# One more level of additions on VectorE ahead of the LayerNorm sums on TensorE

### Which function is being tuned?

```python
def layer_norm(x, g, b):
    mu = jnp.mean(xf, axis=-1, keepdims=True)
    var = jnp.mean(jnp.square(xf - mu), axis=-1, keepdims=True)
    return (xf - mu) * lax.rsqrt(var + LN_EPS) * g + b

h = layer_norm(x, ln_in_g, ln_in_b)                     # "n_" in the kernel
z = h @ w_in                                            # D=1024 -> 1536
y = concat([rms_norm(s5(z)), rms_norm(rglru(z))])
h = layer_norm(ALPHA * h + y @ w_mix_out, ln1)          # "x_", first of the two
mem_n = layer_norm(mem, mem_ln)                         # "m_", once
h = layer_norm(ALPHA * h + cross_attention(h, mem_n), ln2)   # "x_", second
h = layer_norm(ALPHA * h + relu(h @ W1)**2 @ W2, ln3)   # "y_", D_FF=4096
```

### What was edited?

VectorE adds the sums of two rows once more, in place. That is one more 128x512 bf16 addition behind each half of the values and behind each half of the squares, four for each LayerNorm. TensorE then takes 2 rows of values and 2 of squares, 4 matmuls in place of 8, and waits for each row by itself. This happens in three of the LayerNorm groups (n once, x twice, y once in every chunk); the one over the memory keeps its 4 and 8 rows. Each new addition reads what the instruction ahead of it on the same engine wrote, so it waits for that one's semaphore. `dve_norm`, `act_square_pairs` and the order strings stay as they are.

```diff
-    def stats(f, bm, bq, xb, nxb, px, sq, sem, nsq, ps):
-        for i in range(4):
-            if i * px % 4 == 0:
-                PE.wait_ge(S[f + "xb"], nxb - px + 1 + i * px // 4)
-            ins = PE.matmul(bm[:], ones_ln[:], xb[:, i, :], start=i == 0, stop=i == 3)
-        ins.then_inc(S[f + "pm"], 1)
-        for i, row in enumerate(sq):
-            if i * ps % len(sq) == 0:
-                PE.wait_ge(S[f + sem], nsq - ps + 1 + i * ps // len(sq))
-            ins = PE.matmul(bq[:], ones_ln[:], row, start=i == 0, stop=i == len(sq) - 1)
-        ins.then_inc(S[f + "pq"], 1)
+    def stats(f, bm, bq, rows, squares):
+        for out, addends, done in ((bm, rows, "pm"), (bq, squares, "pq")):
+            for i, (row, sem, value) in enumerate(addends):
+                PE.wait_ge(S[f + sem], value)
+                ins = PE.matmul(out[:], ones_ln[:], row, start=i == 0, stop=i == len(addends) - 1)
+            ins.then_inc(S[f + done], 1)
+
+    def fours(f, k, rows, squares):
+        return ([(row, "x4", 2 * k + i + 1) for i, row in enumerate(rows)],
+                [(row, "s4", 2 * k + i + 1) for i, row in enumerate(squares)])
...
-        stats("n_", bm, bq, n_xb, 2 * (n + 1), 2, [n_sq[:, i, :] for i in PAIRED], "s2", 2 * (n + 1), 2)
+        stats("n_", bm, bq, *fours("n_", n, (n_xb[:, 0, :], n_xb[:, 2, :]), (n_sq[:, 0, :], n_sq[:, 4, :])))
...
-        stats("x_", bm, bq, ba if k % 2 else E, 4 * (k + 1), 4, [bb[:, i, :] for i in PAIRED], "s2", 2 * (k + 1), 2)
+        pairs = ba if k % 2 else E
+        stats("x_", bm, bq, *fours("x_", k, (pairs[:, 0, :], pairs[:, 2, :]), (bb[:, 0, :], bb[:, 4, :])))
...
-        stats("y_", bm, bq, yxb, 4 * (n + 1), 4, [ysq[:, i, :] for i in (0, 2, 1, 3)], "s2", 2 * (n + 1), 2)
+        stats("y_", bm, bq, *fours("y_", n, (yxb[:, 0, :], yxb[:, 2, :]), (ysq[:, 0, :], ysq[:, 1, :])))
...
+    def dve_four(f, sem, a, b, *made):
+        DVE.wait_ge(*made)
+        DVE.tensor_tensor(out=a, in0=a, in1=b, op=ALU.add).then_inc(S[f + sem], 1)
+
+    def dve_four_squares(f, sq, h, seen, at=None):
+        at = 4 * h if at is None else at
+        rows, out = sq[:, 4 * h:4 * h + 4, :], sq[:, at:at + 4, :][:, 0:4:2, :]
         DVE.wait_ge(S[f + "sq"], seen)
-        DVE.tensor_tensor(out=rows[:, 0:4:2, :] if out is None else out, in0=rows[:, 0:4:2, :], in1=rows[:, 1:4:2, :],
-                          op=ALU.add).then_inc(S[f + "s2"], 1)
+        pairs = dve_own.mark(DVE.tensor_tensor(out=out, in0=rows[:, 0:4:2, :], in1=rows[:, 1:4:2, :], op=ALU.add))
+        dve_four(f, "s4", sq[:, at, :], sq[:, at + 2, :], *pairs)
...
         DVE.tensor_tensor(out=n_xb[:, 0:2], in0=xt[:, 0:4:2, :], in1=xt[:, 1:4:2, :], op=ALU.add).then_inc(S["n_xb"], 1)
+        dve_four("n_", "x4", n_xb[:, 0, :], n_xb[:, 1, :], S["n_xb"], 2 * n + 1)
...
+                if m % 4 == 3:
+                    dve_four("x_", "x4", pairs[:, m // 2 - 1, :], pairs[:, m // 2, :], S["x_xb"], 8 * n + 4 * i + m // 2 + 1)
                 yield
                 if m >= 5:
-                    dve_pair_squares("x_", bb, m // 2 - 2, 8 * n + 4 * i + 2 * (m // 2 - 1))
+                    dve_four_squares("x_", bb, m // 2 - 2, 8 * n + 4 * i + 2 * (m // 2 - 1))
...
+                        if m % 4 == 3:
+                            dve_four("y_", "x4", yxb[:, m // 2 - 1, :], yxb[:, m // 2, :], S["y_xb"], 4 * n + m // 2 + 1)
...
-        dve_pair_squares("y_", ysq, 1, 4 * n + 4, ysq[:, 1:4:2, :])
+        dve_four_squares("y_", ysq, 1, 4 * n + 4, 1)
```

More of the change, by code:

```diff
@@ L23 @@
 PI = math.pi
-PAIRED = (0, 2, 4, 6)
 VC = {}
@@ L452, in pe_m @@
         held["mm"], held["mq"] = bm, bq
-        stats("m_", bm, bq, m_xb, 1, 1, [m_sq[:, i, :] for i in range(8)], "sq", 2, 2)
+        stats("m_", bm, bq, [(m_xb[:, i, :], "xb", 1) for i in range(4)],
+              [(m_sq[:, i, :], "sq", 1 + i // 4) for i in range(8)])
         yield
@@ L988, in dve_norm @@
         yield
-    def dve_pair_squares(f, sq, h, seen, out=None):
+    def dve_four(f, sem, a, b, *made):
[4 more added lines that the diff above has]
+        rows, out = sq[:, 4 * h:4 * h + 4, :], sq[:, at:at + 4, :][:, 0:4:2, :]
         DVE.wait_ge(S[f + "sq"], seen)
-        rows = sq[:, 4 * h:4 * h + 4, :]
-        DVE.tensor_tensor(out=rows[:, 0:4:2, :] if out is None else out, in0=rows[:, 0:4:2, :], in1=rows[:, 1:4:2, :],
-                          op=ALU.add).then_inc(S[f + "s2"], 1)
+        pairs = dve_own.mark(DVE.tensor_tensor(out=out, in0=rows[:, 0:4:2, :], in1=rows[:, 1:4:2, :], op=ALU.add))
+        dve_four(f, "s4", sq[:, at, :], sq[:, at + 2, :], *pairs)
     def dve_conv(n, t):
@@ L1099, in dve_f @@
         DVE.tensor_tensor(out=n_xb[:, 2:4], in0=xt[:, 4:8:2, :], in1=xt[:, 5:8:2, :], op=ALU.add).then_inc(S["n_xb"], 1)
+        dve_four("n_", "x4", n_xb[:, 2, :], n_xb[:, 3, :], S["n_xb"], 2 * n + 2)
         yield
-        dve_pair_squares("n_", n_sq, 0, 2 * n + 1)
+        dve_four_squares("n_", n_sq, 0, 2 * n + 1)
         yield
-        dve_pair_squares("n_", n_sq, 1, 2 * n + 2)
+        dve_four_squares("n_", n_sq, 1, 2 * n + 2)
         yield
@@ L1258, in dve_y @@
                                                  op1=ALU.add).then_inc(S["y_xb"], 1)
+                        if m % 4 == 3:
+                            dve_four("y_", "x4", yxb[:, m // 2 - 1, :], yxb[:, m // 2, :], S["y_xb"], 4 * n + m // 2 + 1)
                 yield
                 if hf and m == 5:
-                    dve_pair_squares("y_", ysq, 0, 4 * n + 2)
+                    dve_four_squares("y_", ysq, 0, 4 * n + 2)
                     yield
-        dve_pair_squares("y_", ysq, 1, 4 * n + 4, ysq[:, 1:4:2, :])
+        dve_four_squares("y_", ysq, 1, 4 * n + 4, 1)
         yield
@@ L1379, in act_mean @@
         if mean is y_mean:
-            ACT.wait_ge(S["y_s2"], 2 * k + 2)
+            ACT.wait_ge(S["y_s4"], 2 * k + 2)
         ACT.activation(mean[:], bm[:], AF.Copy).then_inc(S[f + "mean"], 1)
```

### What did one profiled run look like?

One profiled execution on the slowest core, in us unless ns is written; L12 is line 12 of the kernel. 1 busy time (PEld: TensorE's weight loads), 2 busy tenths in 40 slices (PEclk: granted clock), 3 DMA queues, 4 the chain that ended last, 5 costly groups with the idle time before them and its releaser, 6 DMA issues.

```text
span 1882.7 us, 29927 instructions; the slowest of 8 cores (1851.2 to 1882.7 us)
## 1 busy us (share of the span) xinstructions
PE 1706.4 (91%) x9212; PEld 805.8 (43%) x9212; DVE 1453.2 (77%) x2550; ACT 1074.1 (57%) x1743; POOL 158.7 (8%) x293
## 2 busy tenths in 40 slices
PE   0988797759999999999999999999899999999895
PEld 0743333324444444444445444444344444444342
DVE  6787768926779889877898798978798889886634
ACT  6666565615653758465774577456827575655422
POOL 0012001020100101010011001100101001100000
PEclk9787778889999999999999999999999999999998
DMA  8688887999866846764577457753756457633541
GB/s 176 200 215 140 229 250 198 233 213 222 245 194 235 275 151 213 263 218 165 193 230 252 167 202 255 248 190 135 263 210 219 154 205 252 220 136 133 173 144 64
DMA packets 84665, 380.38 MB, mean 202 GB/s; under 512 B 10272, under 2 KB 22816, under 8 KB 50080
## 3 DMA queue, kind: packets, MB, share of 16 engines
q1 hardware_dynamic: 71328, 336.78, 52.5%
q0 software_dynamic: 13184, 41.70, 12.9%
HBM read 330.99 MB, written 70.25 MB: 213 GB/s over the span
## 4 chain that ended last, share of the span: by engine, by line
PE 61%; DVE 17%; issue 8%; DMA 6%; ACT 5%; POOL 2%; DVEq 0%; ACTq 0%; SPq 0%; POOLq 0%
PE bank L513 21%; PE bank L707 13%; PE bank L685 4%; PE bank L495 4%; PE bank L496 4%; PE bank L642 3%; DMA U<-UG 2%; PE bank L461 2%; POOL U L1636 2%; DVE ffb L1239 2%; DMA ring<-bf_glu 1%; PE bank L435 1%; PE bank L560 1%; DVE R__63_105 L1031 1%; DVE R L973 1%
## 5 line engine op out<-in xcount | busy, mean ns | idle before, releaser
L513 PE MATMUL bank<-h2b,ring 128*128 128x512 bf16 x1920 | 425.2, 381 | 0.7 <-DVE B__62_104 L1022 0.5
L707 PE MATMUL bank<-ffb,ring 128*128 128x512 bf16 x1536 | 339.9, 379 | 2.5 <-DMA ring<-w_ff2a 1.6
L513 PEld LDWEIGHTS bank<-h2b,ring 128*128 128x128 bf16 x1920 | 187.3, 98 | 226.9 <-issue 6.1
L1575 ACT ACTIVATE rl<-bank 128x512 f32<-128x512 f32 x256 | 148.2, 592 | 202.1 <-PE bank L513 131.7
L707 PEld LDWEIGHTS bank<-ffb,ring 128*128 128x128 bf16 x1536 | 149.4, 98 | 181.1 <-issue 3.5
L1239 DVE TENSOR_TENSOR ffb<-rl 128x512 bf16<-128x512 f32 x256 | 169.2, 688 | 56.9 <-ACT rl L1575 53.6
L1524 ACT ACTIVATE bb<-R,avec 128x512 bf16<-128x512 f32 x128 | 85.3, 713 | 122.3 <-DVE R L1179 122.2
L513 PE MATMUL bank<-hb,ring 128*128 128x512 bf16 x640 | 144.0, 385 | 0.0
L1179 DVE SCALAR_TENSOR_TENSOR R<-R,avec,bank 128x512 f32<-128x512 f32 x128 | 92.5, 745 | 53.9 <-PE bank L513 20.0
L1636 POOL DMA_DIRECT2D U<-UG x128 | 69.4, 552 | 662.5 <-ACT UG L1472 659.8
L1642 POOL DMA_DIRECT2D UG<-U x128 | 69.7, 554 | 412.6 <-ACT U L1448 410.9
(11 more groups left out here) (283 smaller groups left out, 3021.6 us busy)
## 6 DMA issues: line engine op xcount, KB each, us to landing
ring<-bf_ff1a SPq DMA_DIRECT2D x28, 1024.0 KB, 6.5
ring<-bf_ff2a SPq DMA_DIRECT2D x28, 1024.0 KB, 6.9
ring<-bf_ff1b SPq DMA_DIRECT2D x28, 1024.0 KB, 6.5
ring<-bf_ff2b SPq DMA_DIRECT2D x28, 1024.0 KB, 4.9
ring<-sc_c SPq DMA_DIRECT2D x28, 896.0 KB, 7.2
ring<-bf_in SPq DMA_DIRECT2D x21, 1024.0 KB, 6.3
xt<-xT SPq DMA_DIRECT2D x16, 1024.0 KB, 8.5
sc_z<-xt SPq DMA_DIRECT2D x8, 2048.0 KB, 7.8
```

The lines of the kernel that those rows point to most:

```text
L513: ins = PE.matmul(b[:], w[:, m % 4, kt, :], rhs(kt), start=kt == 0, stop=kt == 7)
L707: ins = PE.matmul(b[:], w[:, m % 2, kt, :], ffb[:, kt, :], start=kt == 0, stop=kt == 15)
L1575: ACT.activation(rl[m % 2][:], held["f1", n, hf, m][:], AF.Relu).then_inc(S["relu"], 1)
```

### How fast was the old version?

| | |
|---|---|
| median of 3 runs | 1873.19 us |
| the profiled execution | 1883.74 us, span of its slowest core 1882.7 us |
| spans of the 8 cores | 1851.2 to 1882.7 us |
| TensorE (PE) busy | 1706.4 us, 91% of the span, 9212 matmuls |
| VectorE (DVE) busy | 1453.2 us, 77%, 2550 instructions |
| ScalarE (ACT) busy | 1074.1 us, 57%, 1743 instructions |
| chain of work that ended last | PE 61%, DVE 17%, issue 8%, DMA 6%, ACT 5%, POOL 2% |

### What was predicted before the run?

TensorE was taken to set the pace in mid-run, with VectorE close but under it. About 17 us or somewhat more gained, against 12 us of additions and later waits, was netted to 5 to 10 us: 1866 us, range 1845 to 1886 us.

### Faster or slower?

The kernel now needs 1.6% more time.

The changed kernel took 1903.85 us (median; 1873.61 before on the same chip), a ratio of 1.0155 with a 95% interval of 1.0119 to 1.0191: about 30 us slower, within 2%. In some executions of any of these kernels the cores of one die show a lower granted clock and the time is some per cent longer; ratios and comparisons here leave those executions out. The profiled execution took 1902.7 us, and its cores spanned 1886.8 to 1901.6 us.

The account below looks back on a forecast made before the run.

Parts of the forecast that it names:

- The amounts: Whole run: 128 matmuls of 0.215 us, 27.5 us, leave TensorE; 128 additions with waiting, 73 us, join VectorE.
- The step that failed first: VectorE's added 73 us costs its full length only where VectorE is on the chain, 17%: 12 us.
- The second step that failed: Matmuls removed at the LayerNorm sums pay where TensorE is on the chain, 61% of 27.5 us: 17 us, somewhat more.
- The waits at the sums: At the LayerNorm sums the last matmul waits some 0.5 us later, counting only where TensorE has nothing else queued.
- The way to the other side that was named: Later releases of banks and feed-forward activations stall TensorE over 3.4 us a chunk; at 5 us, 1886 us.
- the later feed-forward activations: Released later by VectorE's longer queue, they and later bank releases stall TensorE by more than 3.4 us a chunk.

### Why was the prediction wrong?

A gain of 5 to 10 us was forecast, and the kernel became 30 us slower; that both lie within 2% doesn't speak for the forecast, as the sign was wrong. The main cause of the measured 30 us is the work that VectorE was given, 68 us of additions and waits in its queue. With the 128 additions made at the same places, but into rows that nobody reads, and with TensorE's eight matmuls and their waits as before, the kernel was slower by a ratio of 1.0194 (1.0157 to 1.0231), 36 us; the mean span of its cores grew by 29.8 us, from 1864.3 to 1894.1 us, and is 1893.7 us in the changed kernel. With TensorE's matmuls alone reduced and no additions, the ratio was 1.0022 (0.9982 to 1.0061): the saving is worth nothing measurable. A chunk below is 512 tokens, an eighth of the run and about 220 us; ln1 is the LayerNorm behind the mixing.

Point by point:

- The amounts were right. The forecast took 128 matmuls of 0.215 us, 27.5 us, off TensorE, and put 128 additions of 0.42 us with 0.15 us of waiting, 73 us, on VectorE. The trace after shows 425 ns each and 13.5 us of waiting, 68 us. The Trainium skill, in "VectorE: DVE Perf Modes", in the section on the perf-mode tiers, says that a two-tensor operation on bf16 from SBUF goes at twice the rate of one in fp32. The rows agree: from 512 to 1024 bf16 columns the time goes from 425 to 687 ns, 0.51 ns for each further column, and from 256 to 512 fp32 columns from 425 to 688 ns, 1.03 ns for each.
- The step that failed first: the added VectorE time was priced at VectorE's share of the chain, 0.17 x 73 = 12 us. It cost 36 us for 68 us, 0.53 for each microsecond, or 0.44 by the mean core. The share tells how much of the one chain that ended last was VectorE's before the change. VectorE was busy for about 190 us of a chunk of 220. When it got longer the chain moved onto it: its share rose to 24% with the additions aside and to 29% with as many additions between the feed-forward squarings. That it had been nearly critical in many more places than it was critical in fits this, but was not measured by itself.
- The price is not owed to the place of the additions. With the same number of additions put between the feed-forward squarings two runs took 1906.83 and 1908.36 us, again 36 us over most runs of the kernel before (37 us in the mean core). TensorE then waited elsewhere. With additions 4 columns wide at the first places (34 us of queue with the waits) the ratio was 1.0069 (1.004 to 1.0098), 13 us, 0.38 for each microsecond.
- The second step that failed: the removed matmuls were credited at TensorE's share, 0.61 x 27.5 = 17 us. TensorE busy for 212 to 215 us of a chunk of about 220 looked like the pace, and it was taken that results are usually fetched without TensorE standing still. But it had stood for 138.9 us already before the change, 46.5 us of them between 500 and 1800 us. And it runs in order, and reaching a wait earlier only lengthens the wait. With the 128 matmuls left out and no additions its stalls over 0.7 us grew from 138.9 to 163.8 us, 24.9 us, nearly the 27.5 us removed. As a mean over the cores the waits for ln1's rows, the softmax rows and the state inputs together went from 26.8 to 39.4 us. In the changed kernel it is the same: with all eight matmuls put back behind the additions the stalls are 162.8 us, with four 187.5 us, and the mean core spans 1893.4 and 1893.7 us. In the second feed-forward product 128 matmuls fewer gave a ratio of 0.9958 (0.9879 to 1.0037) and 8.8 us in the mean core, which is not the full 27.5 us either.
- The Trainium skill, in "Perfetto Trace Analysis", section "Identifying the Most-Contended Engine", advises to optimize the engine of the highest occupancy first, but says that for the tensor engine matmul busy time is not a good measure of how close it is to its roofline. Read so, TensorE's 91% alone doesn't make it the engine to relieve, and VectorE, at 77% the busiest of the others, isn't one to load. The runs agree: a microsecond more on VectorE cost 0.38 to 0.53, while a microsecond less on TensorE brought nothing at the sums and about a third in the feed-forward product.
- The waits at the sums were put at nothing in the forecast's sum. They aren't small: TensorE's waits for the rows of the LayerNorm sums grew from 44.3 to 67.7 us as a mean over the cores (in one ln1 the four matmuls took 2.66 us where eight had taken 1.73). But they add nothing to the time. With these waits kept and all eight matmuls put back the ratio was 1.019 (1.0126 to 1.0255), the same as with nobody waiting for the additions (1.0194). It is the same VectorE delay, met a little earlier.
- The way to the other side that was named, a longer VectorE queue that stalls TensorE by more than the 3.4 us saved in each chunk, is what happened, though not by the waits that were named for it. Its size was too small: 5 us a chunk was taken, and the stalls grew by 187.5 less 138.9 = 48.6 us, 6.1 us a chunk, with a lower granted clock on top. And the later feed-forward activations, named as one reason, hardly show: TensorE's waits for them went from 0.4 to 1.3 us. The stalls grew at the LayerNorm sums, by 23.4 us, and at ln1's rows, the softmax rows and the state inputs, by 17.3 us together.

What stays open: which engine hands the rest of the pace on. The 0.53 says only that about half of what VectorE gets reaches the end. It also stays open why a matmul less is worth a third of its time in the feed-forward product and nothing at the sums.

### What carries over to other kernels?

A share of the chain that ended last is the price of neither engine: before moving work, ask how idle the receiving engine is within one period, and whether what it takes on is more than what the other gives up (here 68 us for 27.5 us). If two engines take turns in setting the pace of an in-order schedule, less work on one becomes waits at its next meeting with the other, while more work on the other shows at once, four to five tenths of it here. Both halves of such an exchange can be measured by themselves: the new work into a row that nobody reads, and the old work simply left out. And where the time is that of the slowest of several cores, the mean core shows differences of a few microseconds that the slowest hides.

### What did the runs show of the hardware?

TensorE's granted clock fell where TensorE had stood waiting, and this took back part of what it saved. Windows of the changed kernel (core 4; the last columns are granted clock, DMA share and GB/s):

```profile
685.00:690.00 5.00, 2.44 (x9) 0.51 (x8) 5.00 (x7) 3.00 (x5) 0.00 (x0) 1.00 0.57 210
690.00:695.00 5.00, 4.48 (x13) 1.42 (x13) 4.79 (x9) 4.23 (x10) 0.00 (x0) 0.66 0.02 3
695.00:700.00 5.00, 5.00 (x25) 2.23 (x23) 5.00 (x5) 3.42 (x9) 0.00 (x0) 1.00 0.00 0
```

TensorE was busy for 2.44 of 5 us while it waited for ln1's rows, and in the next window the granted clock is 0.66 on average, which means that it fell for a time from 2.4 to 1.2 GHz; then it is back at 1.00. From 500 to 1800 us such falls lack 10.9 us of full clock before and 24.3 us after the change. With the additions alone they lack 19.0 us, and in the two kernels with fewer matmuls and no additions 20.3 and 16.9 us. So 9.4 of the 27.5 us saved at the sums and 6.0 of those saved in the feed-forward product can have gone this way, and 8.1 us of what the additions cost; how much of it lies where TensorE sets the pace wasn't measured.
